# Two of sixteen second-table rows of the context's expert steps weighted on VectorE, and three changes at the layers' ends, in a two-layer diffusion trunk

## Chip, cores and metric

One Trainium2 chip, one core. The metric is the device time of one execution in microseconds, median of several runs. Time before: 3106.74 us (3 runs, 3103.06 to 3116.84).

## The reference

Two layers over 256 context tokens and 256 latent tokens of 1024 float32 numbers. Each layer is a mixer (attention in layer 0, gated DeltaNet in layer 1) and then a PEER expert retrieval. The diff acts in PEER:

```python
def _peer(h, wq, k1, k2, u_tab, v_tab):        # h: tokens x 1024
    def blk(tb):                               # 128 tokens
        qh = (tb @ wq).reshape(128, HEADS, 2, DKEY)          # 8 heads
        s1, s2 = scores of qh against k1, k2                 # 128 keys each
        sc, j = top 16 of the sums of (top 16 of s1, top 16 of s2)
        e = ...                                # 16 expert numbers of a token and head
        gate = softmax(sc)
        act = gelu(einsum('thkd,td->thk', u_tab[e], tb))
        return einsum('thk,thkd->td', gate * act, v_tab[e])
x = x + mx[5] * _peer(...)                     # gate vector mx[5]; likewise ctx, in layer 0 alone
```

Layer 0 runs it for 512 tokens, layer 1 for the 256 latent ones. The output is the latent stream.

## The kernel before

PEER goes by steps: one step is one head of one tile of 128 tokens, 32 steps in layer 0 (16 of the context, then 16 of the latent tiles) and 16 in layer 1. A step has 16 rows; for a row GpSimd gathers one 1024-wide row per token from the u table and one from the v table, 512 KB each, into two rings of 8 buffers, the v gathers 22 slots behind the u gathers. VectorE multiplies each gathered u row with the token and sums it, and finds the indices of the step two ahead (`dve_route`) in between. ScalarE builds for each v row a diagonal matrix of its weights, and TensorE multiplies that with the v row and accumulates a tile's 128 rows in two PSUM banks; after a tile VectorE multiplies the sum with the gate and adds it to the residual `R`. In layer 0 other work is woven between the slots in program order: latent attention, projections, the conditioning vectors, and after the context's tiles the context's half of the DeltaNet. At a layer's end 22 v rows are left after the last u row, and the next stage waits for the last residual.

Of the kernel before, what the change touches and what calls it, by code (L numbers as in the profile page):

```python
# [12 lines left out]
ALU = mybir.AluOpType  # L13
# [158 lines left out]
def build(nc, x, ctx_in, cT, ada_b, wstream, small, c_fix, c_dn, keysT, w_uq, w_ukv, conv_w, w_ab,  # L172
          peer_u0, peer_v0, peer_u1, peer_v1, out):
    with ExitStack() as es:
# [3 lines left out]
        def sem(name):  # L178
            return es.enter_context(nc.semaphore(name))
# [63 lines left out]

        u_land = [sem(f"u_landed{i}") for i in range(RING)]
        v_land = [sem(f"v_landed{i}") for i in range(RING)]
        u_read, v_read = sem("u_read"), sem("v_read")
        sc_done, sc_read, idx_ready, top_ready = sem("keyscores_done"), sem("keyscores_read"), sem("idx_ready"), sem("top_ready")
        exp_done, gelu_done, w_ready, diag_done, y_free = (sem("exp_done"), sem("gelu_done"), sem("w_ready"),
                                                          sem("diag_done"), sem("y_free"))
# [815 lines left out]
        def q_of(l, n, side):  # L1065

            t, h = STEPS[l][n]
            return qTs[l, t // 2][:, 2 * h + side, (t % 2) * P:(t % 2 + 1) * P]

        def pe_keyscores(l, n):  # L1070
            g = BASE[l] + n
            b = scbank
            t, h = STEPS[l][n]
            if g:
                nc.tensor.wait_ge(sc_read, g)
            nc.tensor.wait_ge(pa.free, mark["q", l, t // 2, h])
            for side in range(2):
                last = nc.tensor.matmul(b[:, side * NK:(side + 1) * NK], q_of(l, n, side), keys[:, l, side, :], start=True, stop=True)
            last.then_inc(sc_done, 1)
# [4 lines left out]
        def pool_peer(l):  # L1084
            steps = len(STEPS[l])

            def gather(n, k, which):
                g = BASE[l] + n
                m = g * TOPK + k
                ring, land, read = ((uring, u_land, u_read), (vring, v_land, v_read))[which]  # L1090
                if m >= RING:
                    nc.gpsimd.wait_ge(read, m - RING + 1)
                if n == 0 and k < RING and k % 2 == 0:
                    nc.gpsimd.wait_ge(*ring_clear(l, which, k // 2))
                nc.gpsimd.indirect_dma_start(ring[:, m % RING, :], None, tab(l, which),  # L1095
                                             bass.IndirectOffsetOnAxis(idx[:, g % 4, k:k + 1], 0)).then_inc(land[m % RING], 16)

            for slot in range(steps * TOPK + LAG):
                n, k = divmod(slot, TOPK)
                if n < steps:  # L1100
                    if k == 0:
                        nc.gpsimd.wait_ge(idx_ready, BASE[l] + n + 1)
                    gather(n, k, 0)
                if slot >= LAG:
                    gather(*divmod(slot - LAG, TOPK), 1)

        def dve_route(dv, l, n):
# [55 lines left out]
            yield  # L1163
            dv.need(picked)
            if g >= 4:
                nc.vector.wait_ge(v_read, (g - 3) * TOPK)
            nc.vector.scalar_tensor_tensor(out=idx[:, g % 4, :], in0=sel[:, 0:16], scalar=float(NK), in1=sel[:, 16:32],
                                           op0=ALU.mult, op1=ALU.add).then_inc(idx_ready, 1)

        def dve_peer(dv, l):  # L1170
            steps = len(STEPS[l])

            def weights(n):
                g = BASE[l] + n
                par = g % 2
                nc.vector.wait_ge(exp_done, g + 1)
                dv(nc.vector.reciprocal(zs[:, 2 + par:3 + par], zs[:, par:par + 1]))
                nc.vector.wait_ge(gelu_done, g + 1)
                nc.vector.scalar_tensor_tensor(out=w16[:, par, :], in0=gel16[:, par, :], scalar=zs[:, 2 + par:3 + par],
                                               in1=e16[:, par, :], op0=ALU.mult, op1=ALU.mult).then_inc(w_ready, 1)  # L1180

            def residual(i):

                t = STEPS[l][i * HEADS][0]
                s = 0 if t < CTX_TILES else 1
                nc.vector.wait_ge(v_read, (BASE[l] + (i + 1) * HEADS) * TOPK)
                nc.vector.wait_ge(*gate2_ld[l, s])
                yb = ybank[(TILE0[l] + i) % len(ybank)]
                for half in range(2):
                    cc = slice(half * 512, (half + 1) * 512)  # L1190
                    ins = nc.vector.tensor_tensor(ytmp[:, cc], yb[half][:, :], gate2s[l, s][:, cc], ALU.mult)
                ins.then_inc(y_free, 1)
                nc.vector.wait_ge(y_free, TILE0[l] + 2 * l + i + 1)
                ins = nc.vector.tensor_tensor(R[:, t, :], R[:, t, :], ytmp, ALU.add)
                r_ready.give(ins) if t in (CTX_TILES - 1, NT - 1) else dv(ins)

            for n in range(2):
                for _ in dve_route(dv, l, n):
                    pass
            for n in range(steps):  # L1200
                g = BASE[l] + n
                t = STEPS[l][n][0]
                ahead = dve_route(dv, l, n + 2) if n + 2 < steps else iter(())
                for k_ in range(TOPK):
                    m = g * TOPK + k_
                    nc.vector.wait_ge(u_land[m % RING], 16 * (m // RING + 1))
                    nc.vector.scalar_tensor_tensor(out=uring[:, m % RING, :], in0=uring[:, m % RING, :], scalar=1.0,  # L1207
                                                   in1=hts[t // 2 if l == 0 else 0][:, t % 2, :], op0=ALU.mult, op1=ALU.mult,
                                                   accum_out=act16[:, g % 2, k_:k_ + 1]).then_inc(u_read, 1)
                    if k_ == 0 and n:  # L1210
                        weights(n - 1)
                    if k_ == LAG - TOPK and n > HEADS and n % HEADS == 1:
                        residual(n // HEADS - 1)
                    if k_ >= 2:
                        next(ahead, None)
                    if k_ == TOPK - 1:
                        for _ in ahead:
                            pass
                    yield
            weights(steps - 1)  # L1220
            for k_ in range(LAG):
                yield
            residual(steps // HEADS - 1)
            nc.vector.wait_ge(r_ready.sem, r_ready.made)

        def act_peer(l):
# [9 lines left out]
            def diagonal(n, k_):  # L1236
                g = BASE[l] + n
                m = g * TOPK + k_
                if k_ == 0:
                    nc.scalar.wait_ge(w_ready, g + 1)  # L1240
                if m >= DIAG:
                    nc.scalar.wait_ge(v_read, m - DIAG + 1)
                nc.scalar.activation(diag[:, m % DIAG, :], ident, ACT.Copy, scale=w16[:, g % 2, k_:k_ + 1]).then_inc(diag_done, 1)  # L1243

            softmax(0)
            softmax(1)
            for slot in range(steps * TOPK + LAG):
                n, k_ = divmod(slot, TOPK)
                g = BASE[l] + n
                m = slot - LAG + AHEAD  # L1250
                if 0 <= m < steps * TOPK:
                    diagonal(*divmod(m, TOPK))
                if k_ == LAG - TOPK + 1 and 1 <= n and n + 1 < steps:
                    softmax(n + 1)
                if k_ == TOPK - 1 and n < steps:
                    nc.scalar.wait_ge(u_read, (g + 1) * TOPK)
                    nc.scalar.activation(gel16[:, g % 2, :], act16[:, g % 2, :], ACT.Gelu).then_inc(gelu_done, 1)  # L1257
                yield

        def pe_peer(l):  # L1260
            steps = len(STEPS[l])
            for slot in range(steps * TOPK + LAG):
                n, k_ = divmod(slot, TOPK)
                if k_ == 1 and n + 2 < steps:
                    pe_keyscores(l, n + 2)
                if slot >= LAG:
                    m = BASE[l] * TOPK + slot - LAG
                    i, row = divmod(slot - LAG, HEADS * TOPK)
                    yb = ybank[(TILE0[l] + i) % len(ybank)]
                    if row == 0 and i >= len(ybank):  # L1270
                        nc.tensor.wait_ge(y_free, TILE0[l] + 2 * l + i + 1 - len(ybank))
                    nc.tensor.wait_ge(v_land[m % RING], 16 * (m // RING + 1))
                    nc.tensor.wait_ge(diag_done, m + 1)
                    for half in range(2):
                        last = nc.tensor.matmul(yb[half][:, :], diag[:, m % DIAG, :],  # L1275
                                                vring[:, m % RING, half * 512:(half + 1) * 512],
# [971 lines left out]
        def _(pe):  # L2248
# [28 lines left out]
            for c in range(3):  # L2277
                for _ in pe_wq(1, 1, Q, hTl, (c,)):
                    pass
                if c < 2:  # L2280
                    pe_keyscores(1, c)
            weave(pe_peer(1), pe_wq(1, 1, Q, hTl, range(3, 8)), 4 * RATE)

        @block.scalar
        def _(act):
# [10 lines left out]
            act_norm_last()  # L2296
            for _ in act_wq(1, 1, range(3)):
                pass
            weave(act_peer(1), act_wq(1, 1, range(3, 8)), 4 * RATE)

        @block.vector
        def _(dve):
# [13 lines left out]
            dve_odd_out(dv)  # L2316
            dve_odd_residual(dv)
            dve_norm_last(dv)
            weave(dve_peer(dv, 1), no_work((4,) * 10), 4 * RATE)

        @block.gpsimd
        def _(pool):
# [14 lines left out]
        def _(sp):  # L2337
# [46 lines left out]
                    row_store(sp, n - 2)  # L2384
            for j in range(48, 56):
                GF.load(sp, wstream, j)
            sp.wait_ge(v_read, NT * HEADS * TOPK)
            for j in range(len(H.order)):
                if j == 16:
                    for done in mark["dn_done"]:  # L2390
# [2 lines left out]
            for j in range(len(Q.order)):  # L2393
                Q.load(sp, wstream, j)

            sp.wait_ge(r_ready.sem, r_ready.made)
            sp.dma_start(out[0].rearrange("(t p) d -> p t d", p=P), R[:, CTX_TILES:NT, :]).then_inc(out_st, 16)
            sp.wait_ge(out_st, 16)

def _shape_constants():
# [80 lines left out]
```

## Time and profile before

| | |
|---|---|
| median of 3 runs | 3106.74 us |
| profiled execution, its own time | 3114.24 us |
| its span | 3112.4 us |
| busy: TensorE, VectorE, ScalarE, GpSimd | 85%, 63%, 24%, 57% |
| granted TensorE clock, mean | 0.954 |
| HBM read over the span | 947.91 MB, 305 GB/s |

```profile
## 2 busy tenths in 40 slices
PE   7888898799899989899889898966667877777778
DVE  1335557777665555588999971555854766666652
PEclk9999999999999999999999998987888999999999
DMA  7344899999999999999988895300013999999998
GB/s 311 122 143 168 336 410 348 355 370 359 392 410 411 411 411 413 411 400 388 351 311 314 312 341 219 122 27 1 1 67 137 323 372 409 409 409 403 406 406 316
## 4 chain that ended last, share of the span: by engine, by line
PE 46%; DMA 17%; POOL 15%; DVE 13%; issue 7%; ACT 2%; SPq 0%; DVEq 0%; ACTq 0%
```

A slice is 77.8 us. Layer 0's PEER runs from about 280 to 1910 us, its context steps up to about 1080 us; layer 1's from about 2400 us to the end. The DMA line is the mean busy share of the 16 DMA engines, and GB/s is what they moved.

### The profile page before, as it was taken

To read this page: it belongs to the slowest core of one execution; us is meant where nothing else is said; L and a number is where in the kernel's file an instruction comes from. 1 tells how busy PE (TensorE), PEld (TensorE's weight loads), DVE (VectorE), ACT (ScalarE), POOL (GpSimd) and SP (SyncE) were. 2 spreads that over 40 slices of the span, in tenths; PEclk is the share of its full clock that TensorE was granted. 3 is DMA by queue.
4 is the path that set the end of the run, shared out by engine and by line. 5 is a ranking of instruction groups with operands and counts; after the bars stand their busy time and mean duration, and the time that the engine had idled before them with its cause. 6 is when DMAs were issued, how large, how long until landed. Compare 5 with 4: busy or idle time off the path is not lost.

```text
span 3112.4 us, 29759 instructions
## 1 busy us (share of the span) xinstructions
PE 2645.7 (85%) x9660; PEld 1499.7 (48%) x9660; DVE 1964.8 (63%) x4719; ACT 742.7 (24%) x1758; POOL 1763.7 (57%) x1631
## 2 busy tenths in 40 slices
PE   7888898799899989899889898966667877777778
PEld 4557463354456433366455555756556522222223
DVE  1335557777665555588999971555854766666652
ACT  2221213233122111233222222322221222222221
POOL 1012667777777676677766672003310777777775
PEclk9999999999999999999999998987888999999999
DMA  7344899999999999999988895300013999999998
GB/s 311 122 143 168 336 410 348 355 370 359 392 410 411 411 411 413 411 400 388 351 311 314 312 341 219 122 27 1 1 67 137 323 372 409 409 409 403 406 406 316
DMA packets 244823, 951.05 MB, mean 306 GB/s; under 512 B 28545, under 2 KB 28993, under 8 KB 228673
## 3 DMA queue, kind: packets, MB, share of 16 engines
q0 software_dynamic: 223472, 809.16, 67.9%
q1 hardware_dynamic: 21200, 140.01, 11.6%
q8 instruction: 80, 1.31, 0.2%
q14 instruction: 71, 0.57, 0.0%
HBM read 947.91 MB, written 1.15 MB: 305 GB/s over the span
## 4 chain that ended last, share of the span: by engine, by line
PE 46%; DMA 17%; POOL 15%; DVE 13%; issue 7%; ACT 2%; SPq 0%; DVEq 0%; ACTq 0%
PE bank L1275 18%; DMA big<-in_peer_v_dram,big 16%; POOL big L1095 15%; PE bank L972 4%; PE bank L1492 4%; PE bank L390 4%; PE bank L517 3%; DVE big L1207 2%; PE bank L904 2%; PE bank L2119 1%; PE bank L778 1%; PE bank L786 1%; DVE big L1820 1%; PE bank L1731 1%; DVE big L1819 1%
## 5 line engine op out<-in xcount | busy, mean ns | idle before, releaser
L1275 PE MATMUL bank<-big 128*128 128x512 f32 x3072 | 1466.4, 613 | 226.4 <-DMA big<-in_peer_v_dram,big 217.8
L1207 DVE SCALAR_TENSOR_TENSOR big<-big 128x1024 f32<-128x1024 f32 x768 | 936.1, 1222 | 503.8 <-DMA big<-in_peer_u_dram,big 496.4
L1095 POOL DMA_INDIRECT big<-in_peer_u_dram,big x768 | 844.0, 1099 | 484.4 <-issue 224.1
L1275 PEld LDWEIGHTS bank<-big 128*128 128x128 f32 x3072 | 551.6, 193 | 987.0 <-issue 497.9
L1095 POOL DMA_INDIRECT big<-in_peer_v_dram,big x768 | 833.5, 1085 | 328.4 <-issue 172.3
L1243 ACT ACTIVATE big<-fix,big 128x128 f32<-128x128 f32 x768 | 276.2, 395 | 606.9 <-PE bank L1275 559.6
L1918 POOL TENSOR_TENSOR big<-big 128x512 f32<-128x512 f32 x20 | 31.4, 1569 | 297.2 <-ACT big L1776 250.8
L390 PE MATMUL bank<-big,cs 128*2 128x256 f32 x768 | 180.5, 390 | 17.6 <-DMA big<-in_wstream_dram 12.6
L972 PE MATMUL bank<-big 128*128 128x256 f32 x768 | 173.4, 385 | 1.7 <-ACT big L2160 1.0
L972 PEld LDWEIGHTS bank<-big 128*128 128x128 f32 x768 | 148.2, 194 | 29.3 <-issue 10.1
L1492 PE MATMUL bank<-big 128*128 128x256 f32 x640 | 147.9, 386 | 5.8 <-ACT big L1567 5.8
L1776 ACT ACTIVATE big<-bank 128x512 f32<-128x512 f32 x96 | 56.7, 597 | 351.2 <-PE bank L1731 242.2
L1492 PEld LDWEIGHTS bank<-big 128*128 128x128 f32 x640 | 121.6, 193 | 32.5 <-issue 13.2
L390 PEld LDWEIGHTS bank<-big,cs 128*2 128x2 f32 x768 | 63.3, 87 | 134.9 <-issue 43.6
L517 PE MATMUL bank<-big 128*128 128x256 f32 (+1 forms) x512 | 110.7, 375 | 2.6 <-ACT big L489 2.6
L431 POOL DMA_DIRECT2D big<-in_ada_b_dram x20 | 10.6, 529 | 179.2 <-DVE negs L416 178.4
L517 PEld LDWEIGHTS bank<-big 128*128 128x128 f32 x512 | 95.5, 193 | 22.6 <-issue 11.4
L1731 PE MATMUL bank<-big 128*128 128x128 f32 x320 | 54.8, 325 | 53.3 <-DVE big L1820 44.5
L1731 PEld LDWEIGHTS bank<-big 128*128 128x128 f32 x320 | 47.7, 227 | 71.0 <-DVE big L1820 58.8
L413 DVE SCALAR_TENSOR_TENSOR big<-bank,big 2x256 f32<-2x256 f32 x48 | 19.6, 408 | 93.4 <-PE bank L390 74.5
L1257 ACT ACTIVATE big<-big 128x16 f32<-128x16 f32 x48 | 10.4, 216 | 274.2 <-DVE big L1207 274.0
L983 ACT ACTIVATE big<-bank 128x256 f32<-128x256 f32 x48 | 18.4, 384 | 217.9 <-PE bank L972 217.9
(330 smaller groups left out, 2799.9 us busy)
## 6 DMA issues: line engine op xcount, KB each, us to landing
big<-in_wstream_dram SPq DMA_DIRECT2D x124, 1024.0 KB, 8.0
big<-in_peer_u_dram,big POOLq DMA_INDIRECT x768, 6.6
big<-in_peer_v_dram,big POOLq DMA_INDIRECT x768, 6.7
big<-mods_scratch POOLq DMA_DIRECT2D x7, 512.0 KB, 5.1
big<-mods_scratch SPq DMA_DIRECT2D x5, 512.0 KB, 16.2
big<-in_c_dn_dram SPq DMA_DIRECT2D x1, 1216.0 KB, 12.0
R<-in_ctx_in_dram SPq DMA_DIRECT2D x1, 1024.0 KB, 9.7
R<-in_x_dram SPq DMA_DIRECT2D x1, 1024.0 KB, 7.4
```

What stands on the lines that cost most here:

```text
L390: last = nc.tensor.matmul(b[0:2, 0:WCH], sc[:, kk, :], w[:, kk, :], start=(kk == 0), stop=(kk == KD - 1))
L517: last = nc.tensor.matmul(b[:, 0:n], hTs[:, kk, i * P:(i + 1) * P], w[:, kk, 0:n], start=(kk == 0), stop=(kk == KD - 1))
L904: last = nc.tensor.matmul(b[:, 0:WCH], oTs[s][:, kk, i * P:(i + 1) * P], w[:, kk, :], start=(kk == 0), stop=(kk == KD - 1))
L972: last = nc.tensor.matmul(b[:, 0:256], w[:, kk, cb * P:(cb + 1) * P], hT_[:, kk, :], start=(kk == 0), stop=(kk == KD - 1))
L1095: nc.gpsimd.indirect_dma_start(ring[:, m % RING, :], None, tab(l, which), bass.IndirectOffsetOnAxis(idx[:, g % 4, k:k + 1], 0)).then_inc(l ...
L1207: nc.vector.scalar_tensor_tensor(out=uring[:, m % RING, :], in0=uring[:, m % RING, :], scalar=1.0, in1=hts[t // 2 if l == 0 else 0][:, t % ...
L1243: nc.scalar.activation(diag[:, m % DIAG, :], ident, ACT.Copy, scale=w16[:, g % 2, k_:k_ + 1]).then_inc(diag_done, 1)
L1275: last = nc.tensor.matmul(yb[half][:, :], diag[:, m % DIAG, :], vring[:, m % RING, half * 512:(half + 1) * 512], start=(row == 0), stop=(r ...
L1492: last = nc.tensor.matmul(b[:, 0:XW], w[:, kk, (i % 2) * P:(i % 2 + 1) * P], o.hT[:, kk, :], start=(kk == 0), stop=(kk == KD - 1))
L1731: last = nc.tensor.matmul(b[:, v * P:(v + 1) * P], b_.CT[:, v, :], b_.Xc[:, v, :], start=True, stop=True)
L1776: pa.release(nc.scalar.activation(dst, quad(b[:, :]), ACT.Copy))
L1918: block_ready.give(nc.gpsimd.tensor_tensor(b_.CT, b_.LT, over_units(lvl[:, li, 0]), ALU.mult))
```

## The change

It takes rows 5 and 12 of each step's 16 v rows in the context's tiles off TensorE and ScalarE: VectorE multiplies the gathered row with its weight and accumulates it in `ytmp`, which the tile's residual adds to the PSUM sum ahead of the gate. At each layer's end every second one of the last 22 v rows goes the same way. The last residual is cut into halves, and the output store into three pieces. At a layer's start the second step's route is spread between the first step's rows, not ahead of them. In layer 1 the projections of the later heads are woven at a quarter of the former rate.

```diff
+        ROWS = {0: NT * HEADS * TOPK, 1: (2 * NT - CTX_TILES) * HEADS * TOPK}
+        def on_dve(m):
+            if m < CTX_TILES * HEADS * TOPK:
+                return m % TOPK in (5, 12)
+            return m % 2 == 1 and any(end - LAG <= m < end - 1 for end in ROWS.values())
...
-                if m >= RING:
-                    nc.gpsimd.wait_ge(read, m - RING + 1)
+                if m >= RING and which and on_dve(m - RING):
+                    nc.gpsimd.wait_ge(vd_read, dve_rows(m - RING + 1))
+                elif m >= RING:
+                    nc.gpsimd.wait_ge(read, pe_rows(m - RING + 1) if which else m - RING + 1)
...
+                    if t < CTX_TILES:
+                        nc.vector.wait_ge(vd_read, dve_rows((i + 1) * HEADS * TOPK))
+                        ins = nc.vector.tensor_tensor(ytmp[:, cc], yb[half][:, :], ytmp[:, cc], ALU.add)
+                    else:
+                        ins = nc.vector.tensor_tensor(ytmp[:, cc], yb[half][:, :], gate2s[l, s][:, cc], ALU.mult)
...
+                if t < CTX_TILES:
+                    dv(nc.vector.tensor_tensor(ytmp, ytmp, gate2s[l, s], ALU.mult))
...
-            for n in range(2):
-                for _ in dve_route(dv, l, n):
-                    pass
+            def row(slot):
+                m = BASE[l] * TOPK + slot - LAG
+                if slot < LAG or not on_dve(m):
+                    return
+                g, k_ = divmod(m, TOPK)
+                nc.vector.wait_ge(v_land[m % RING], 16 * (m // RING + 1))
+                nc.vector.wait_ge(w_ready, g + 1)
+                w = w16[:, g % 2, k_:k_ + 1]
+                if not on_dve(m - 2) and (m >= CTX_TILES * HEADS * TOPK or m % (HEADS * TOPK) == 5):
+                    ins = nc.vector.tensor_scalar(ytmp, vring[:, m % RING, :], w, None, ALU.mult)
+                else:
+                    nc.vector.wait_ge(vd_read, dve_rows(m))
+                    ins = nc.vector.scalar_tensor_tensor(out=ytmp, in0=vring[:, m % RING, :], scalar=w, in1=ytmp,
+                                                         op0=ALU.mult, op1=ALU.add)
+                ins.then_inc(vd_read, 1)
+            def last_residual():
+                t = NT - 1
+                nc.vector.wait_ge(v_read, pe_rows(ROWS[l]))
+                nc.vector.wait_ge(vd_read, dve_rows(ROWS[l]))
+                nc.vector.wait_ge(*gate2_ld[l, 1])
+                gate = gate2s[l, 1]
+                yb = ybank[0]
+                h0, h1 = slice(0, 512), slice(512, 1024)
+                a0 = dv.put(nc.vector.tensor_tensor(ytmp[:, h0], yb[0][:, :], ytmp[:, h0], ALU.add))
+                nc.vector.tensor_tensor(ytmp[:, h1], yb[1][:, :], ytmp[:, h1], ALU.add).then_inc(y_free, 1)
+                dv.need(a0)
+                b0 = dv.put(nc.vector.tensor_tensor(ytmp[:, h0], ytmp[:, h0], gate[:, h0], ALU.mult))
+                nc.vector.wait_ge(y_free, TILE0[l] + 2 * l + steps // HEADS)
+                b1 = dv.put(nc.vector.tensor_tensor(ytmp[:, h1], ytmp[:, h1], gate[:, h1], ALU.mult))
+                dv.need(b0)
+                ins = nc.vector.tensor_tensor(R[:, t, h0], R[:, t, h0], ytmp[:, h0], ALU.add)
+                r_ready.give(ins) if l else dv.put(ins)
+                dv.need(b1)
+                r_ready.give(nc.vector.tensor_tensor(R[:, t, h1], R[:, t, h1], ytmp[:, h1], ALU.add))
+            for _ in dve_route(dv, l, 0):
+                pass
+            first = dve_route(dv, l, 1)
...
-                    if k_ == 0 and n:
+                    if k_ == 2 and n:
                         weights(n - 1)
...
-                    if k_ >= 2:
+                    if n:
+                        row(n * TOPK + k_)
+                    if n == 0:
+                        for _ in range(2):
+                            next(first if k_ < 8 else ahead if k_ >= 10 else iter(()), None)
+                    elif k_ >= 2:
                         next(ahead, None)
...
             for k_ in range(LAG):
+                row(steps * TOPK + k_)
                 yield
-            residual(steps // HEADS - 1)
+            last_residual()
...
-                if k_ == 1 and n + 2 < steps:
+                if k_ == (1 if n else 9) and n + 2 < steps:
                     pe_keyscores(l, n + 2)
-                if slot >= LAG:
-                    m = BASE[l] * TOPK + slot - LAG
+                m = BASE[l] * TOPK + slot - LAG
+                if slot >= LAG and not on_dve(m):
...
-                    nc.tensor.wait_ge(diag_done, m + 1)
+                    nc.tensor.wait_ge(diag_done, pe_rows(m + 1))
...
-            weave(pe_peer(1), pe_wq(1, 1, Q, hTl, range(3, 8)), 4 * RATE)
+            weave(pe_peer(1), pe_wq(1, 1, Q, hTl, range(3, 8)), RATE)
...
-            sp.wait_ge(r_ready.sem, r_ready.made)
-            sp.dma_start(out[0].rearrange("(t p) d -> p t d", p=P), R[:, CTX_TILES:NT, :]).then_inc(out_st, 16)
-            sp.wait_ge(out_st, 16)
+            o3 = out[0].rearrange("(t p) d -> p t d", p=P)
+            sp.wait_ge(r_ready.sem, RES1[2] + 1)
+            sp.dma_start(o3[:, 0, :], R[:, CTX_TILES, :]).then_inc(out_st, 16)
+            for half in range(2):
+                cc = slice(half * 512, (half + 1) * 512)
+                sp.wait_ge(r_ready.sem, RES1[2] + 2 + half)
+                sp.dma_start(o3[:, 1, cc], R[:, NT - 1, cc]).then_inc(out_st, 16)
+            sp.wait_ge(out_st, 48)
```

## Rows read from the trace of the kernel before

**Rows 1.** The chain that ended last, in order of time: start us, us, what.

```profile
1869.16 39.77 PE bank L1275 x92
...
3065.65 39.77 PE bank L1275 x92
```

**Rows 2.** Stretches: engines' busy us (x instructions), PEclk, DMA share, GB/s.

```profile
340.00:722.00 382.00, 348.03 (x1107) 184.30 (x1106) 274.03 (x690) 113.34 (x283) 290.04 (x254) 0.97 0.99 374
722.00:1077.00 355.00, 326.08 (x1058) 183.14 (x1058) 222.18 (x565) 82.68 (x205) 255.34 (x235) 0.98 1.01 398
1077.00:1475.00 398.00, 376.36 (x1233) 183.12 (x1232) 266.84 (x679) 105.05 (x248) 282.19 (x247) 0.99 1.02 405
...
2900.00:3000.00 100.00, 77.18 (x162) 27.50 (x163) 62.15 (x152) 23.84 (x56) 76.67 (x77) 1.00 1.02 404
```

**Rows 3.** The page's part 5, costliest groups, for a v and a u row.

```profile
L1275 PE MATMUL bank<-big 128*128 128x512 f32 x3072 | 1466.4, 613 | 226.4 <-DMA big<-in_peer_v_dram,big 217.8
L1207 DVE SCALAR_TENSOR_TENSOR big<-big 128x1024 f32<-128x1024 f32 x768 | 936.1, 1222 | 503.8 <-DMA big<-in_peer_u_dram,big 496.4
```

More of the change, by code:

```diff
@@ L245, in build @@
         v_land = [sem(f"v_landed{i}") for i in range(RING)]
-        u_read, v_read = sem("u_read"), sem("v_read")
+        u_read, v_read, vd_read = sem("u_read"), sem("v_read"), sem("v_read_by_vector")
         sc_done, sc_read, idx_ready, top_ready = sem("keyscores_done"), sem("keyscores_read"), sem("idx_ready"), sem("top_ready")
@@ L1068, in q_of, with dve_rows, pe_rows @@
             return qTs[l, t // 2][:, 2 * h + side, (t % 2) * P:(t % 2 + 1) * P]
+        ROWS = {0: NT * HEADS * TOPK, 1: (2 * NT - CTX_TILES) * HEADS * TOPK}
[3 more added lines that the diff above has]
+            return m % 2 == 1 and any(end - LAG <= m < end - 1 for end in ROWS.values())
+        dve_before = [0]
+        for m_ in range(ROWS[1]):
+            dve_before.append(dve_before[-1] + on_dve(m_))
+        def dve_rows(m):
+            return dve_before[m]
+        def pe_rows(m):
+            return m - dve_before[m]
         def pe_keyscores(l, n):
@@ L1165, in dve_route @@
             if g >= 4:
-                nc.vector.wait_ge(v_read, (g - 3) * TOPK)
+                nc.vector.wait_ge(v_read, pe_rows((g - 3) * TOPK))
             nc.vector.scalar_tensor_tensor(out=idx[:, g % 4, :], in0=sel[:, 0:16], scalar=float(NK), in1=sel[:, 16:32],
@@ L1185, in residual @@
                 s = 0 if t < CTX_TILES else 1
-                nc.vector.wait_ge(v_read, (BASE[l] + (i + 1) * HEADS) * TOPK)
+                nc.vector.wait_ge(v_read, pe_rows((BASE[l] + (i + 1) * HEADS) * TOPK))
                 nc.vector.wait_ge(*gate2_ld[l, s])
@@ L1190, in residual @@
                     cc = slice(half * 512, (half + 1) * 512)
-                    ins = nc.vector.tensor_tensor(ytmp[:, cc], yb[half][:, :], gate2s[l, s][:, cc], ALU.mult)
+                    if t < CTX_TILES:
[3 more added lines that the diff above has]
+                        ins = nc.vector.tensor_tensor(ytmp[:, cc], yb[half][:, :], gate2s[l, s][:, cc], ALU.mult)
@@ L1192, in residual @@
                 ins.then_inc(y_free, 1)
                 nc.vector.wait_ge(y_free, TILE0[l] + 2 * l + i + 1)
+                if t < CTX_TILES:
+                    dv(nc.vector.tensor_tensor(ytmp, ytmp, gate2s[l, s], ALU.mult))
                 ins = nc.vector.tensor_tensor(R[:, t, :], R[:, t, :], ytmp, ALU.add)
-                r_ready.give(ins) if t in (CTX_TILES - 1, NT - 1) else dv(ins)
-            for n in range(2):
-                for _ in dve_route(dv, l, n):
-                    pass
+                r_ready.give(ins) if t == CTX_TILES - 1 or l else dv(ins)
@@ L1213, in dve_peer @@
                         residual(n // HEADS - 1)
-                    if k_ >= 2:
+                    if n:
[4 more added lines that the diff above has]
+                    elif k_ >= 2:
                         next(ahead, None)
+                    if n == 0 and k_ == 7:
+                        for _ in first:
+                            pass
                     if k_ == TOPK - 1:
@@ L1238, in diagonal @@
                 m = g * TOPK + k_
+                if on_dve(m):
+                    return
                 if k_ == 0:
@@ L1241, in diagonal @@
                 if m >= DIAG:
-                    nc.scalar.wait_ge(v_read, m - DIAG + 1)
+                    nc.scalar.wait_ge(v_read, pe_rows(m - DIAG + 1))
                 nc.scalar.activation(diag[:, m % DIAG, :], ident, ACT.Copy, scale=w16[:, g % 2, k_:k_ + 1]).then_inc(diag_done, 1)
             softmax(0)
-            softmax(1)
             for slot in range(steps * TOPK + LAG):
@@ L1252, in act_peer @@
                     diagonal(*divmod(m, TOPK))
-                if k_ == LAG - TOPK + 1 and 1 <= n and n + 1 < steps:
+                if k_ == (LAG - TOPK + 1 if n else TOPK - 2) and n + 1 < steps:
                     softmax(n + 1)
@@ L2298, in _ @@
                 pass
-            weave(act_peer(1), act_wq(1, 1, range(3, 8)), 4 * RATE)
+            weave(act_peer(1), act_wq(1, 1, range(3, 8)), RATE)
         @block.vector
@@ L2318, in _ @@
             dve_norm_last(dv)
-            weave(dve_peer(dv, 1), no_work((4,) * 10), 4 * RATE)
+            weave(dve_peer(dv, 1), no_work((4,) * 10), RATE)
         @block.gpsimd
@@ L2386, in _ @@
                 GF.load(sp, wstream, j)
-            sp.wait_ge(v_read, NT * HEADS * TOPK)
+            sp.wait_ge(v_read, pe_rows(ROWS[0]))
+            sp.wait_ge(vd_read, dve_rows(ROWS[0]))
             for j in range(len(H.order)):
```

## The prediction

> Two things bound the kernel where the change acts. At each layer's end TensorE alone works off the last v rows: both tails are one unbroken chain of 92 matmuls, 39.77 us for 23 rows, 1.73 us a row [rows 1]. In the context's steps TensorE and the DMA queues share the bound: TensorE is busy 91% of 340 to 722 us and 92% of 722 to 1077 us, while the DMA engines are at a share of 0.99 and 1.01 with 374 and 398 GB/s [rows 2].
>
> Tails: 11 of the last 22 rows leave TensorE, so it needs about 21 us; VectorE needs 11 times about 1.2 us [rows 3]. A 512 KB gather at 404 GB/s takes 1.30 us [rows 2], so 22 take 28.5 us, and this becomes the limit. Each tail shrinks by about 10.5 us, both by 21. The longer last residual and the split store roughly cancel. The layers' starts and the slower weaving in layer 1 spare TensorE a crowd of matmuls during the ramp: about 4 us.
>
> Context: 32 rows leave TensorE, 32 x 1.73 = 55 us of its work, and VectorE takes on 39 us (1.22 us each [rows 3]) with over 100 us idle in each stretch. The bytes stay. Against 405 GB/s just behind, the two stretches have 29 and 6 us of unused transfer time [rows 2], which caps the gain at 35 us; as TensorE isn't the one waited for all the time, I take half, 17 us.
>
> Sum: 21 + 4 + 17 = 42 us less, 3065 us.
>
> The strongest way to the other side: VectorE, now waiting in program order for v rows to land, reads u rows later, its ring holds the gathers back, and the context grows by 1 us a moved row and more, which eats the tails' gain and gives 3120 us.
>
> I expect 3065 us, 3043 to 3087, faster by over 0.5% with a chance of 0.87, within 0.5% 0.10, slower 0.03.

## The result, and the profile after

| | before | after |
|---|---|---|
| median of 22 runs each | 3112.72 us | 3095.05 us |
| ratio, 95% interval | | 0.9942 (0.9929 to 0.9955) |
| span of the profiled execution | 3112.4 us | 3094.5 us |

The kernel got 0.58% faster, 17.7 us, where 42 us were forecast. 3095 us lies above the range of 3043 to 3087 us.

The page of the kernel after, parts 1, 2 and 5 (the groups of the v rows, of VectorE's u and v rows, and of GpSimd's gathers):

```profile
PE 2578.2 (83%) x9452; PEld 1461.3 (47%) x9452; DVE 2033.7 (66%) x4779; ACT 720.3 (23%) x1706; POOL 1779.3 (57%) x1631
...
GB/s 312 123 138 175 320 411 394 347 360 353 393 410 412 410 411 412 411 401 386 341 325 319 311 330 247 132 28 1 1 33 145 321 388 408 404 406 406 409 403 357
...
L1351 PE MATMUL bank<-big 128*128 128x512 f32 x2864 | 1391.6, 618 | 261.2 <-DMA big<-in_peer_v_dram,big 253.7
L1273 DVE SCALAR_TENSOR_TENSOR big<-big 128x1024 f32<-128x1024 f32 x768 | 936.1, 1222 | 506.7 <-DMA big<-in_peer_u_dram,big 498.9
L1117 POOL DMA_INDIRECT big<-in_peer_v_dram,big x768 | 855.4, 1114 | 304.4 <-issue 167.9
...
L1238 DVE SCALAR_TENSOR_TENSOR big<-big 128x1024 f32<-128x1024 f32 x48 | 61.6, 1283 | 32.8 <-DMA big<-in_peer_v_dram,big 32.6
```

Of [rows 3]'s 3072 matmuls 208 are gone, four for each of 52 rows: 32 in the context and 10, not 11, at each layer's end. TensorE is 75 us less busy there, and its idle time before these matmuls grew from 226.4 to 261.2 us.

The chain that ended last, after (start us, us, what). The two unbroken runs of 92 matmuls of [rows 1] are gone; DMA landings and pairs of rows stand in their place:

```profile
1889.14 6.41 DMA big<-in_peer_v_dram,big
1895.59 3.71 PE bank L1351 x8
...
3077.67 6.51 DMA big<-in_peer_v_dram,big
3084.22 3.71 PE bank L1351 x8
```

The stretches of [rows 2], after (same columns):

```profile
340.00:722.00 382.00, 328.63 (x1064) 173.73 (x1064) 299.51 (x724) 113.77 (x279) 300.15 (x258) 0.97 0.99 377
722.00:1077.00 355.00, 306.98 (x992) 171.87 (x992) 239.23 (x575) 76.44 (x187) 263.75 (x237) 0.97 1.01 400
```

TensorE is 19 us less busy in each of them, VectorE 25 and 17 us busier, GpSimd 10 and 8 us. What moves through the DMA engines is nearly the same: 377 and 400 GB/s for 374 and 398. The 38 us of work that left TensorE in them show in the pace as 4 us at most, as the table says.

Where the two traces part, from the start times of the u rows (VectorE's operation on a gathered u row, counted within layer 0, where the context has the first 256) and of the last matmuls:

| | before, us | after, us | gained since the line above |
|---|---|---|---|
| 1st u row, layer 0 | 288.0 | 284.6 | 3.4 |
| 33rd u row | 373.7 | 373.8 | -3.5 |
| 273rd (near the end of the context's v rows) | 1108.0 | 1104.0 | 4.0 |
| last u row, layer 0 | 1867.9 | 1864.7 | -0.8 |
| last v matmul, layer 0 | 1908.3 | 1898.7 | 6.4 |
| 1st gather, layer 1 | 2406.6 | 2399.5 | -2.5 |
| last u row, layer 1 | 3064.3 | 3056.1 | 1.1 |
| last v matmul, layer 1 | 3104.8 | 3087.3 | 9.3 |
| end | 3112.4 | 3094.5 | 0.4 |

Each kernel has one trace. In the code that none of the runs below changes, from the 305th to the last u row of layer 0, the eight traces take 651.8 to 655.8 us, so a difference of 4 us or less between two traces is no evidence by itself.

### The profile page after: what moved, and what is told of

The parts are those of the page before. It is cut to its first block, busy times and chain, and to the rows that moved or that the text cites. A ratio compares the mean times of both kernels' runs of the same rounds, so it can differ in the third digit from the quotient of the medians.

```text
span 3094.5 us, 29357 instructions
## 1 busy us (share of the span) xinstructions
PE 2578.2 (83%) x9452; PEld 1461.3 (47%) x9452; DVE 2033.7 (66%) x4779; ACT 720.3 (23%) x1706; POOL 1779.3 (57%) x1631
## 4 chain that ended last, share of the span: by engine, by line
PE 38%; DMA 21%; POOL 16%; DVE 15%; issue 9%; ACT 2%; SPq 0%; DVEq 0%; POOLq 0%; ACTq 0%
DMA big<-in_peer_v_dram,big 19%; POOL big L1117 16%; PE bank L1351 14%; PE bank L1568 4%; PE bank L390 4%; PE bank L517 3%; PE bank L972 2%; DVE big L1273 2%; PE bank L904 1%; DMA big<-in_peer_u_dram,big 1%; PE bank L2195 1%; DVE big L1896 1%; PE bank L1807 1%; DVE big L1895 1%; PE bank L1820 1%
## 5 line engine op out<-in xcount | busy, mean ns | idle before, releaser
L1351 PE MATMUL bank<-big 128*128 128x512 f32 x2864 | 1391.6, 618 | 261.2 <-DMA big<-in_peer_v_dram,big 253.7
L1273 DVE SCALAR_TENSOR_TENSOR big<-big 128x1024 f32<-128x1024 f32 x768 | 936.1, 1222 | 506.7 <-DMA big<-in_peer_u_dram,big 498.9
L1117 POOL DMA_INDIRECT big<-in_peer_v_dram,big x768 | 855.4, 1114 | 304.4 <-issue 167.9
L1351 PEld LDWEIGHTS bank<-big 128*128 128x128 f32 x2864 | 511.8, 193 | 984.9 <-DMA big<-in_peer_v_dram,big 539.2
L1320 ACT ACTIVATE big<-fix,big 128x128 f32<-128x128 f32 x716 | 253.0, 394 | 630.9 <-PE bank L1351 423.6
L972 PEld LDWEIGHTS bank<-big 128*128 128x128 f32 x768 | 149.6, 196 | 37.1 <-issue 11.5
L1568 PEld LDWEIGHTS bank<-big 128*128 128x128 f32 x640 | 121.8, 193 | 33.0 <-issue 13.2
L517 PEld LDWEIGHTS bank<-big 128*128 128x128 f32 x512 | 95.2, 193 | 22.8 <-issue 11.4
L1238 DVE SCALAR_TENSOR_TENSOR big<-big 128x1024 f32<-128x1024 f32 x48 | 61.6, 1283 | 32.8 <-DMA big<-in_peer_v_dram,big 32.6
L1807 PEld LDWEIGHTS bank<-big 128*128 128x128 f32 x320 | 46.5, 222 | 70.9 <-DVE big L1896 59.8
## 6 DMA issues: line engine op xcount, KB each, us to landing
big<-in_c_dn_dram SPq DMA_DIRECT2D x1, 1216.0 KB, 11.8
```

What stands on the lines that cost most here:

```text
L517: last = nc.tensor.matmul(b[:, 0:n], hTs[:, kk, i * P:(i + 1) * P], w[:, kk, 0:n], start=(kk == 0), stop=(kk == KD - 1))
L972: last = nc.tensor.matmul(b[:, 0:256], w[:, kk, cb * P:(cb + 1) * P], hT_[:, kk, :], start=(kk == 0), stop=(kk == KD - 1))
L1238: ins = nc.vector.scalar_tensor_tensor(out=ytmp, in0=vring[:, m % RING, :], scalar=w, in1=ytmp, op0=ALU.mult, op1=ALU.add)
L1568: last = nc.tensor.matmul(b[:, 0:XW], w[:, kk, (i % 2) * P:(i % 2 + 1) * P], o.hT[:, kk, :], start=(kk == 0), stop=(kk == KD - 1))
L1807: last = nc.tensor.matmul(b[:, v * P:(v + 1) * P], b_.CT[:, v, :], b_.Xc[:, v, :], start=True, stop=True)
```

## Experiments

The DMA share, the TensorE chain and GpSimd's gathers all run near full in the context, so three theories were set against each other: GpSimd's issue of gathers, held up by VectorE, sets the pace (issue); the transferred bytes do (bytes); or TensorE does, as the prediction had it.

### The layers' ends alone

```diff
-                return m % TOPK in (5, 12)
+                return False
...
-                    if t < CTX_TILES:            # both places in residual()
+                    if False:
```

> The changes at the layers' ends and starts stay; the context's 32 rows are back on TensorE and ScalarE, and the context's residual is as it was. Three theories. Issue: GpSimd issues gathers back to back through much of the context, so relieving TensorE changes little and the added VectorE work lengthens the gathers; the context's part is worth -4 to +6 us, and this kernel takes 0.993 to 0.997 of the kernel before. Bytes: the DMA engines set the pace, the context's part is worth 0 and this kernel takes the changed kernel's 0.994. The prediction's: taking 32 rows off TensorE is worth about 17 us, and something else went missing; this kernel takes about 1.000 of the kernel before, and the 273rd u row starts about 13 us later than in the changed kernel.

Measured: 3101.36 us, ratio 0.9962 (0.9947 to 0.9977) to the kernel before. The 273rd u row starts at 1105.5 us, 1.5 us after the changed kernel's. So the context's part is worth 1.5 us in the traces and 0.002 (about 6 us, within the intervals anything from 0 to 12) in the times. The 17 us of the prediction are refuted. Issue stands, and so do bytes by the trace, though the ratio lies a little above their 0.994.

### VectorE weights 8 of 1024 columns

```diff
+                cc = slice(0, 8 if m < CTX_TILES * HEADS * TOPK else D)
...
-                    ins = nc.vector.scalar_tensor_tensor(out=ytmp, in0=vring[:, m % RING, :], scalar=w, in1=ytmp,
+                    ins = nc.vector.scalar_tensor_tensor(out=ytmp[:, cc], in0=vring[:, m % RING, cc], scalar=w, in1=ytmp[:, cc],
```

> As the changed kernel, but of the context's 32 rows VectorE weights and sums 8 of the 1024 columns (the first row of each tile whole), so TensorE stays relieved, every wait stays, and VectorE loses 30 operations of 1.28 us each. That part of the sum is left out. Issue: the gathers that ran beside those operations shorten by about 0.4 us each, the context gets 8 to 14 us shorter than in the changed kernel, and the kernel takes 0.990 to 0.992 of the kernel before. Bytes: no change, 0.994. The prediction's (TensorE is the bound and VectorE has room): no change, 0.994.

Measured: 3085.46 us, 0.9911 (0.9891 to 0.9931), the number that the issue theory gave. The trace doesn't back it up: the 273rd u row starts at 1102.8 us, 1.2 us ahead of the changed kernel, not 8 to 14. 7 of the profile's 8.5 us came behind the context, in code that is the same in both, and what shortened it there wasn't found. So the ratio is no evidence for the theory, and the added VectorE work alone isn't what hides 17 us.

### Both engines work the 32 rows

```diff
+        def off_pe(m):
+            return m >= CTX_TILES * HEADS * TOPK and on_dve(m)
...
-                if on_dve(m):
+                if off_pe(m):
                     return                       # diagonal()
...
-                if slot >= LAG and not on_dve(m):
+                if slot >= LAG and not off_pe(m):    # pe_peer()
```

pe_rows() counts by off_pe, and a gather waits for both readers of its buffer.

> As the changed kernel, but the context's 32 rows are worked by both engines: VectorE weights and sums them, and TensorE and ScalarE do them too, as in the kernel before; they are counted twice in the sum. Issue: VectorE's rows cost 8 to 14 us against the ends-only kernel, about 0.998 of the kernel before. Bytes: as ends-only, 0.994. The prediction's: TensorE's 55 us come back and cost 17 us against the changed kernel, 1.000; the issue theory could give nearly that too, so it is set against the ends-only kernel, with which the prediction's theory has it level.

Measured: 3106.99 us, 0.9979 (0.9965 to 0.9993). The 273rd u row starts at 1112.7 us: 7.2 us after the ends-only kernel and 8.7 us after the changed one. In the times it is 5 us behind the first, with intervals that overlap, and 11 us behind the second. VectorE's rows have a price (just under the 8 to 14 of issue), and TensorE's relief, with that price paid, is worth about as much (the prediction's 17 us missed here too). Each is worth some 7 to 9 us when the other engine is loaded; with the other one free the traces show 1.2 us for VectorE's rows (against the kernel with 8 columns) and 2.7 us for TensorE's (1105.5 us less 1102.8), which is within what traces differ by.

### Narrow gathers for the 32 rows

```diff
+                cc, src = slice(0, D), tab(l, which)
+                if which and m < CTX_TILES * HEADS * TOPK and on_dve(m):
+                    cc, src = slice(0, 128), src.rearrange("n (a b) -> (n a) b", b=128)
-                nc.gpsimd.indirect_dma_start(ring[:, m % RING, :], None, tab(l, which),
+                nc.gpsimd.indirect_dma_start(ring[:, m % RING, cc], None, src,
```

> As the changed kernel, but the v gathers of the context's 32 moved rows fetch 512 bytes per token, not 4096, from a flattened view of the same table, into the first 128 columns; the rest of those rows is what the buffer held. As many gathers, 14.7 MB less. Bytes: at 400 GB/s the context gets up to 37 us shorter, 0.982 to 0.985 of the kernel before. Issue: no less GpSimd work, so at most a few us, 0.991 to 0.994. The prediction's: between, 0.988 to 0.994.

Measured: 3080.93 us, 0.9887 (0.9865 to 0.991), between the theories; by the trace each holds in a stretch of its own. From the 49th to the 209th u row (about 424 to 906 us) 20 narrow gathers save 9.2 MB, 22 us at 410 GB/s, and the stretch takes 482.4 us where the changed kernel's takes 475.6: nothing gained. (It began 4.4 us earlier; why it then took 6.8 us more wasn't looked into.) From the 209th to the 305th row it takes 298.6 us for 305.8, 7.2 us less, for 9 narrow gathers, 4.1 MB or 10 us at 410 GB/s. So bytes set the pace from about 900 us on, and not in the stretch ahead of it as a whole.

### The context's u rows with one input, with and without the 32 rows on VectorE

```diff
+                    if m < CTX_TILES * HEADS * TOPK:
+                        nc.vector.tensor_reduce(act16[:, g % 2, k_:k_ + 1], uring[:, m % RING, :], AX.X,
+                                                ALU.add).then_inc(u_read, 1)
+                    else:
                         nc.vector.scalar_tensor_tensor(out=uring[:, m % RING, :], in0=uring[:, m % RING, :], scalar=1.0,
```

> As the changed kernel, but the context's 256 u rows are each summed by one TENSOR_REDUCE over the gathered row, not multiplied with the token and summed: about the same 1.22 us of VectorE, one SBUF input in place of two. The product with the token is left out. In the traces so far a gather that starts while VectorE works on a u row ends 0.81 us after that operation, one that starts beside a TENSOR_REDUCE takes its plain 0.94 us. Issue (GpSimd's gathers, held up by VectorE, set the pace of the context up to about 860 us): gathers between 400 and 800 us average 1.00 us or less, not 1.12 to 1.22, the 209th u row comes 15 to 45 us earlier than in the changed kernel, and the kernel takes 0.979 to 0.989 of the kernel before. Bytes or TensorE as the pace there: the gathers shorten but wait instead, and the 209th row moves by less than 5 us, 0.992 to 0.996.

> As the ends-only kernel (the context's 32 rows on TensorE), with the context's u rows as TENSOR_REDUCE of one input as in the run beside it. If GpSimd's held-up gathers hid what relieving TensorE is worth, this kernel is slower than the one with the 32 rows on VectorE by 10 to 30 us at the 209th u row, where the two with the true u rows are 1 us apart. If TensorE isn't near the bound even then, the two are within 4 us there.

Measured, with the 32 rows on VectorE: 3057.55 us, 0.9803 (0.9752 to 0.9854), the 209th u row at 868.0 us, 35.8 us ahead of the changed kernel's 903.9. With them on TensorE: 3067.69 us, 0.9835 (0.9782 to 0.9888), the 209th row at 872.4 us, the 273rd at 1072.7 us for 1069.7. The reduction took 1.21 us, as long as the operation that it replaced. The stretch from 400 to 800 us in the kernel before, in the changed kernel and in these two, in this order (columns of [rows 2]):

```profile
400.00:800.00 400.00, 364.55 (x1150) 186.24 (x1148) 296.58 (x745) 118.19 (x294) 306.05 (x268) 0.98 0.98 368
```

```profile
400.00:800.00 400.00, 341.63 (x1087) 173.99 (x1086) 321.20 (x769) 115.04 (x278) 314.35 (x270) 0.98 0.99 372
```

```profile
400.00:800.00 400.00, 353.02 (x1146) 187.46 (x1145) 329.45 (x662) 120.37 (x291) 286.27 (x290) 0.97 1.02 406
```

```profile
400.00:800.00 400.00, 374.46 (x1207) 198.34 (x1206) 299.62 (x632) 125.18 (x311) 279.34 (x288) 0.98 1.01 399
```

GpSimd's column is the last one ahead of the clock: 306.05 us for 268 gathers, 1.14 us each, 1.16 in the changed kernel, and 0.99 and 0.97 with one-input u rows. VectorE is busier than ever in the third row, and the pace still went up. That settles it for issue in this stretch: it isn't how busy VectorE is, but what its operations hold. The expectation for the pair missed: at the 209th row the two are 4.3 us apart, just outside "within 4" and far from 10 to 30. At the 161st they are 9.9 us apart (724.9 and 734.8), so TensorE comes near the bound once GpSimd is free. From 600 to 800 us the first of the two moves 409 and 410 GB/s, as much as the byte-bound stretch behind, so that bytes take most of its lead away again is likely, but not tested.

## Why the prediction was wrong

**What the change gained, it gained at the layers' ends.** The forecast was 21 us for the two tails, 4 us for the layers' starts, 17 us for the context's 32 rows, 42 in all; the kernel got 17.7 us faster (0.9942). With the context's 32 rows put back on TensorE and the other changes kept, the kernel still ran at 0.9962 of the kernel before, 11.8 us faster, with an interval of 7 to 17 us.

**The tails: right in mechanism, a quarter of the 21 us missing.** The step was that 11 of the last 22 v rows leave TensorE and that the gathers, 1.30 us each, then set the tail. That happened, with the gathers 1.36 us apart in layer 1 and 1.39 in layer 0: from the last u row (VectorE's operation on a gathered row of the u table) to the last v matmul layer 1 went from 40.5 to 31.2 us and layer 0 from 40.4 to 34.0 us, 15.7 us together. The chain of waits now goes from a v row's DMA straight to the last two TensorE rows. Only 10 rows moved (the odd rows among the last 22 without the last one). What the sum left out is the landing: in layer 1 the last gather but one was issued at 3077.67 us, 21.5 us after the last u row, but its row landed only at 3084.18, and two rows of 1.86 us on TensorE follow. Most of what is missing is missing in layer 0, where the last gather was issued 26.1 us after the last u row, for 22.8 in layer 1: 19 gathers were still to be issued there and not 17. In both layers a gather that started inside one of VectorE's moved rows took longer than the plain 0.94 us, up to 1.98. The longer residual and the cut store did cancel, 0.4 us gained.

**The starts: 4 us forecast, about none seen.** Layer 0's first u row starts 3.4 us earlier, and the 33rd starts where it did (373.8 and 373.7 us): the second route's 8 us weren't removed, only moved among the first rows. From layer 1's first gather to its last u row 1.1 us was gained, less than two traces of the same code differ by.

**The context: 17 us forecast, 2 to 6 measured. This is the step that failed.** The prediction read TensorE as 91% busy beside DMA engines that moved 374 GB/s where they moved 405 just behind, took the difference for transfer time that a relieved TensorE could use, and took half. Between the changed kernel and the one with the 32 rows back on TensorE the context's end (the start of layer 0's 273rd u row; the context has the first 256, and its v rows run 22 slots behind) differs by 1.5 us in the traces and by 0.002 of the time, about 6 us. What set the pace from 500 to 800 us was neither TensorE nor the bytes: GpSimd issued the gathers back to back, at 1.14 us each instead of 0.94, because they were held up by VectorE's operations, and the moved rows added more of those operations (from 400 to 800 us a gather took 1.14 us before and 1.16 after). The freed TensorE time became waiting. What TensorE waited for from 400 to 800 us (us in total, times, longest), before and after:

```profile
PE bank L1275 <- DMA big<-in_peer_v_dram,big: 35.2, 38, 2.8
```

```profile
PE bank L1351 <- DMA big<-in_peer_v_dram,big: 54.7, 49, 3.5
```

TensorE did 23 us less there and waited 20 us more, for the same v rows. The DMA that it waited for hadn't been asked for earlier: GpSimd issues two gathers per slot, and between 500 and 800 us it had no gap over 0.4 us between them in either kernel. From 400 to 800 us 268 gathers at 1.14 us with 0.3 us between them make 386 of the 400 us. The prediction had the figure in hand: in the stretch from 340 to 722 us, from which it took TensorE's 348 us, GpSimd is busy for 290 us with 254 gathers, and with 0.3 us between two that makes 366 of the 382 us. Its sum has no term for GpSimd. Over the whole span GpSimd's 57% looks harmless.

**Why a gather takes 1.14 us.** A gather that starts while VectorE is idle takes 0.937 us (557 of them before, none over 0.96). One that starts inside a u row's multiply-and-sum, with over 0.1 us of it left, ends 0.81 us after that operation ends (median of 645 in the kernel before; 0.806 to 0.813 for the middle eight tenths; four that started in the operation's first 0.05 us weren't held). In the changed kernel, GpSimd and VectorE in order of time around 555 us (start us, us, engine, line):

```profile
553.53 1.23 POOL L1117 DMA_INDIRECT big<-in_peer_u_dram,big  x1 [0.30 <-issue]
555.07 1.78 POOL L1117 DMA_INDIRECT big<-in_peer_v_dram,big  x1 [0.30 <-issue]
557.15 0.94 POOL L1117 DMA_INDIRECT big<-in_peer_u_dram,big  x1 [0.30 <-issue]
```

```profile
554.82 1.23 DVE L1273 SCALAR_TENSOR_TENSOR big<-big 128x1024 f32<-128x1024 f32 x1
555.97 0.08 DVE L1273 DVE_READ_ACCUMULATOR big<-big 128x1 f32 x1
555.97 1.28 DVE L1238 SCALAR_TENSOR_TENSOR big<-big 128x1024 f32<-128x1024 f32 x1
```

The gather begins inside the u row (554.82 to 556.05) and ends at 556.85, 0.80 us behind it: 1.78 us for an instruction of 0.94. The moved v row right behind (L1238) is one more operation of the same kind. The Trainium skill, "SBUF — State Buffer", section "SBUF: two separate sides", says that VectorE and GpSimd share one pair of SBUF ports as an exclusive lock, taken by VectorE for an operation in a mode that uses two ports, or for one with two SBUF inputs ("only against a GpSimd op that reads SBUF"), and held for the whole instruction by whichever starts first. For a VectorE operation that started first the trace agrees, with the gather's end 0.81 us behind the operation's. The other way round it doesn't: 618 of the 768 u rows before started while a gather ran, and none of these took over 1.26 us, for 1.22 on average. The measurement decides here: a running gather doesn't hold VectorE up.

**Shown by taking it away.** With the context's u rows summed by a one-input reduction of the same length (1.21 us; the product with the token left out), the kernel took 3057.55 us, 0.9803 of the kernel before. The 224 gathers that started inside such a reduction took 0.932 to 0.941 us. The 209th u row came 35.8 us earlier than in the changed kernel, at 406 GB/s from 400 to 800 us instead of 372:

```profile
620.29 0.94 POOL L1117 DMA_INDIRECT big<-in_peer_u_dram,big  x1 [0.31 <-issue]
621.53 0.94 POOL L1117 DMA_INDIRECT big<-in_peer_v_dram,big  x1 [0.30 <-issue]
622.77 0.94 POOL L1117 DMA_INDIRECT big<-in_peer_u_dram,big  x1 [0.30 <-issue]
```

```profile
620.08 1.22 DVE L1274 TENSOR_REDUCE big<-big 128x1 f32<-128x1024 f32 x1 [0.54 <-DMA big<-in_peer_u_dram,big]
...
622.64 1.22 DVE L1274 TENSOR_REDUCE big<-big 128x1 f32<-128x1024 f32 x1 [0.56 <-DMA big<-in_peer_u_dram,big]
```

**Not every one-input operation is free.** The reduction also writes one number per partition where the multiply-and-sum writes 1024, and the number of inputs isn't the whole rule; operations that all the kernels share tell these apart. A TENSOR_TENSOR with one input in SBUF and one in PSUM that writes 512 columns to SBUF holds nothing: in the traces of the eight kernels run, 69 gathers started over 0.1 us into one and with over 0.2 us of it left, and took 0.93 to 0.94 us. A one-input TENSOR_SCALAR from SBUF to SBUF over 512 or 1024 columns does hold: all 35 gathers that started in one with over 0.2 us of it left ended 0.80 to 0.81 us behind its end. One of each in the changed kernel, the gather first:

```profile
1624.23 0.94 POOL L1117 DMA_INDIRECT big<-in_peer_u_dram,big  x1 [0.30 <-issue]
1624.19 0.68 DVE L1971 TENSOR_TENSOR big<-big,bank 128x512 f32<-128x512 f32 x1
...
1660.35 1.10 POOL L1117 DMA_INDIRECT big<-in_peer_u_dram,big  x1 [0.31 <-issue]
1659.90 0.75 DVE L1918 TENSOR_SCALAR big<-big 128x512 f32<-128x512 f32 x2
```

**How far TensorE and VectorE matter.** The 273rd u row started at 1105.5 us with the 32 rows on TensorE, at 1104.0 on VectorE, at 1102.8 with TensorE relieved and VectorE working 8 of a row's 1024 columns, and at 1112.7 with both engines working the rows. The first three are no further apart than traces of the same code; relieving TensorE with hardly anything added to VectorE gained 2.7 us, not 17. Loading both engines costs 7 to 9 us, so the costs don't add up per moved row. (In the times the kernel with 8 columns is further ahead, 0.9911, but of the 8.5 us that its trace gains on the changed kernel 7 come behind the context, in code that is the same in both.) Why they meet only there was not taken apart further: in that kernel a gather also waits for two readers of its buffer.

**From about 900 us on the bytes set the pace.** With the moved rows' gathers cut to an eighth of their bytes, the 20 ahead of the 209th u row gained nothing (482.4 us for 475.6), and the 9 behind it 7.2 us, against 10 us of transfer at 410 GB/s. From 900 to 1100 us both kernels move 411 GB/s. A small share of TensorE in it isn't ruled out: GpSimd waited there for TensorE to free a v buffer, in the changed kernel up to 3.9 us at a time. The prediction had this stretch right, with 6 us of unused transfer time as its cap.

**The rival named in the prediction** (VectorE waits for v rows, holds the ring back, 3120 us) didn't come: from 380 to 1110 us GpSimd waited for a moved row on VectorE once, 0.7 us, and for u rows twice, 0.9 us together.

## What to carry to other kernels

Where a stretch moves fewer bytes than its neighbour at the same DMA share, look at who issues the transfers before crediting the busiest compute engine: add the issuer's busy time and its fixed gaps in that stretch (here 306 + 80 of 400 us). Before moving work to VectorE beside a stream of GpSimd gathers, look in the trace at what the gathers take beside each kind of operation: here a TENSOR_REDUCE cost them nothing, nor did a TENSOR_TENSOR with one input in PSUM, while operations with two SBUF inputs and the one-input TENSOR_SCALAR held them. What paid here was to split a chain of one engine without a gap, as in the two tails; add the last landing and the last rows to what it shrinks to.

## What the runs showed of the hardware that was not expected

Layer 1's steps have two paces with the same code. Past its first two, a step of 16 slots mostly takes 41 to 42 us, or 43.5 to 45.5 us for several steps running, and the change from the slower to the faster falls at another step in each trace: behind the fourth in the kernel before and in the changed one, behind about the eighth in the kernel with the context's 32 rows put back on TensorE; the kernel in which VectorE works 8 columns of these rows has no slow steps. From 2600 to 2650 us, these last two in this order:

```profile
2600.00:2650.00 50.00, 35.90 (x76) 12.80 (x76) 29.72 (x74) 10.05 (x25) 39.33 (x36) 1.00 0.99 377
```

```profile
2600.00:2650.00 50.00, 38.65 (x82) 13.67 (x81) 33.38 (x91) 13.05 (x31) 38.24 (x39) 1.00 1.02 405
```

In the slower pace GpSimd takes 39.33 us for 36 gathers, 1.09 us each, in the faster 0.98. A likely reason is that a gather that starts inside a u row finishes late, which puts a later gather inside a u row again; that isn't shown, and what ends it wasn't looked for. In layer 1 the profile of the kernel with the 32 rows back on TensorE is about 14 us longer from the first gather to the last u row than the changed kernel's, most of what the forecast gave the whole context, so the start times inside layer 0 judge the context better than the ratios do.
